# Retention's mean: taken out of the values instead of out of each head's result

## What was changed

The means of each token's values are taken per head by VectorE as soon as a value tile is in its banks (a sum, times -1/128, in a corner of the small tile `stat`), and ScalarE adds them as a bias when it copies the values out, in two copies of 128 columns in place of one of 256. The products with ones that took each head's mean, and the centring, are gone. Squares, sums of squares and norms move into the loop over heads, one or two heads behind the product; the gated forms of heads 0 and 1 move into it too, and those of heads 2 and 3 between the softplus steps.

```diff
@@ TensorE, loop over heads, behind the product with the values
                     full(mm, "retY", l, hd)
+                    if hd > 1:
+                        sum_squares(("ret", hd - 2), l, 1, T)
@@ TensorE, after the loop
-                def ret_mean(hd):
-                    pe.wait_ge(*event("ret_y", l, hd))
-                    ps = next_bank("retM", l, hd, until=("ret_centre", l, hd))
-                    full(pe.matmul(ps[:, 0:T], ones, y2(hd), start=True, stop=True), "retM", l, hd)
-
                 sb_scores(0)
                 sb_scores(1)
-                for hd in range(4):
-                    ret_mean(hd)
+                sum_squares(("ret", 2), l, 1, T)
                 gate_tile(12)
+                sum_squares(("ret", 3), l, 1, T)
                 sb_tail(0)
                 sb_tail(1)
                 sb_scores(2)
-                for hd in range(4):
-                    sum_squares(("ret", hd), l, 1, T)
                 sb_scores(3)
@@ ScalarE, projections
-                    elif name in ("rv", "sv"):
+                    elif name == "rv":
                         for t in range(2):
-                            copy_values(name, l, i, t, vals2[name][:, t, 256 * i:256 * i + 256], (name, l, i, t))
+                            act.wait_ge(*event("rv_mean", l, i, t))
+                            for a in range(2):
+                                head = slice(256 * i + P * a, 256 * i + P * a + P)
+                                ins = act.activation(vals2["rv"][:, t, head], bank(("rv", l, i, t))[:, P * a:P * a + P], ACT.Identity,
+                                                     bias=stat[:, 2 * i + t, a:a + 1])
+                            ins.then_inc(*signal("v_copied", "rv", l, i, t))
...
@@ ScalarE, loop over heads and after it
                     high_y(4 + hd)
+                    if hd:
+                        ret_square(hd - 1)
+                    if hd > 1:
+                        rms(("ret", hd - 2), l, P, P, T, ("gated", l, hd - 2))
                 gate_logistic(11)
...
-                def ret_square(hd):
-                    act.wait_ge(*event("ret_centre", l, hd))
-                    square(("ret", hd), l, 0, 1, y2(hd))
-
+                ret_square(3)
                 sb_softplus(0)
+                rms(("ret", 2), l, P, P, T, ("gated", l, 2))
                 sb_softplus(1)
-                ret_square(0)
-                ret_square(1)
                 gate_split(12)
                 gate_exp(12)
-                ret_square(2)
-                ret_square(3)
+                high_y(0)
+                rms(("ret", 3), l, P, P, T, ("gated", l, 3))
                 gate_logistic(12)
-                for hd in range(4):
-                    rms(("ret", hd), l, P, P, T, ("gated", l, hd))
                 sb_weight(0)
...
                 sb_softplus(3)
-                high_y(0)
                 high_y(1)
@@ VectorE, projections
+                    elif name == "rv":
+                        for t in range(2):
+                            means = stat[:, 2 * i + t, 0:2]
+                            dve.wait_ge(*event("psum_full", "rv", l, i, t))
+                            then(dve.tensor_reduce(means, bank(("rv", l, i, t))[:, 0:2 * P].rearrange("p (h e) -> p h e", h=2), AXX, ALU.add))
+                            dve.tensor_scalar(means, means, -1.0 / P, None, ALU.mult).then_inc(*signal("rv_mean", l, i, t))
@@ VectorE, loop over heads and after it
                         low_y(3 + hd)
+                    if hd > 2:
+                        ret_gated(hd - 3)
...
                 sb_logit(0)
                 sb_logit(1)
-                ret_centre(0)
-                ret_centre(1)
                 sb_softplus(0)
+                ret_gated(2)
                 sb_softplus(1)
-                ret_centre(2)
-                ret_centre(3)
                 gate_split(12)
                 gate_silu(12)
                 sb_tail(0)
                 sb_logit(2)
                 sb_tail(1)
                 gate_product(12)
-                for hd in range(4):
-                    ret_gated(hd)
+                low_y(0)
+                ret_gated(3)
                 sb_softplus(2)
...
                 sb_tail(2)
-                low_y(0)
                 low_y(1)
```

More of the change, by code:

```diff
@@ L1665, in _ @@
                             act.activation(delta[:, 3, :], delta[:, 2, :], ACT.Ln, bias=one).then_inc(*signal("dt_log", l))
-                    elif name in ("rv", "sv"):
+                    elif name == "rv":
                         for t in range(2):
-                            copy_values(name, l, i, t, vals2[name][:, t, 256 * i:256 * i + 256], (name, l, i, t))
+                            act.wait_ge(*event("rv_mean", l, i, t))
[4 more added lines that the diff above has]
+                            ins.then_inc(*signal("v_copied", "rv", l, i, t))
+                    elif name == "sv":
+                        for t in range(2):
+                            copy_values("sv", l, i, t, vals2["sv"][:, t, 256 * i:256 * i + 256], ("sv", l, i, t))
                 def gate_split(n):
@@ L1701, in _, with ret_square @@
                         square(("ssd", g), l, k, 2, y2(4 + 2 * g + k))
+                def ret_square(hd):
+                    act.wait_ge(*event("ret_y", l, hd))
+                    square(("ret", hd), l, 0, 1, y2(hd))
                 for hd in range(4):
@@ L2514, in _, with ret_gated @@
                 ssd_y(3)
+                def ret_gated(hd):
+                    dve.wait_ge(*event("rs", ("ret", hd), l))
+                    dve.wait_ge(*event("squared", ("ret", hd), l, 0))
+                    then(dve.tensor_tensor(y2(hd), y2(hd), given("rs", (("ret", hd), l))[:, 0:T], ALU.mult))
+                    dve.tensor_tensor(y2(hd), y2(hd), gate[:, hd, :], ALU.mult).then_inc(*signal("gated", l, hd))
                 for hd in range(5):
```

## What the kernel has to compute

```python
y = (y_intra + y_inter).reshape(b, s, h, dv).astype(jnp.float32)
mu = jnp.mean(y, axis=-1, keepdims=True)
var = jnp.mean(jnp.square(y - mu), axis=-1, keepdims=True)
y = (y - mu) * lax.rsqrt(var + NORM_EPS)
# later, in the layer:  y_ret = retention(q, k, v) * silu(ret_g)
```

## Baseline

| | |
|---|---|
| median of 3 runs | 2050.56 us (2047.15 to 2051.21) |
| the profiled execution | 2047.98 us, span 2046.0 us |
| PE busy | 1922.9 us (94%) |
| DVE busy | 1366.8 us (67%) |
| ACT busy | 921.2 us (45%) |
| projections, first layer of block two | about 1454 to 1562 us of the span |
| retention's loop, first layer | about 1607 to 1627 us |
| stick-breaking, first layer | about 1627 to 1658 us |
| the same in the second layer | some 305 us later |

### One profiled run, no edit

The page is one execution under the profiler, slowest core; times in us unless marked ns, Lnnn a source line. Parts: engine busy times, 40 slices in busy tenths (PEclk is TensorE's granted clock), DMA queues, the critical chain, the costliest instruction groups (busy, mean ns, idle before and its releaser), DMA issues.

```text
span 2046.0 us, 29608 instructions
## 1 busy us (share of the span) xinstructions
PE 1922.9 (94%) x11518; PEld 1604.7 (78%) x11518; DVE 1366.8 (67%) x2447; ACT 921.2 (45%) x1625; POOL 27.8 (1%) x56
## 2 busy tenths in 40 slices
PE   7999997999999999999998998999999989999987
PEld 3776553788878888887764798999999879999877
DVE  6665477778577777766567566666776755776764
ACT  3345365444442332345546555444444543444552
POOL 0000000000000000000000000000000000000000
PEclk9999998999999999999999999999999999999998
DMA  6331300454345455413140255454454324454323
GB/s 280 121 107 56 121 21 1 150 187 157 124 165 178 172 185 183 147 71 132 43 159 21 100 176 188 171 185 165 155 159 142 113 83 156 157 163 144 104 73 103
DMA packets 56473, 272.18 MB, mean 133 GB/s; under 512 B 6416, under 2 KB 7568, under 8 KB 39184
## 3 DMA queue, kind: packets, MB, share of 16 engines
q1 hardware_dynamic: 48848, 225.40, 32.3%
q0 software_dynamic: 7488, 44.90, 6.4%
HBM read 269.22 MB, written 1.05 MB: 132 GB/s over the span
## 4 chain that ended last, share of the span: by engine, by line
PE 71%; DVE 15%; ACT 7%; issue 4%; DMA 1%; SPq 0%; ACTq 0%; DVEq 0%
PE bank L534 17%; PE bank L536 17%; PE bank L535 17%; PE bank L867 2%; DVE small_lo L1861 2%; ACT w_parts L1355 2%; PE bank L875 2%; PE bank L685 2%; PE bank L570 1%; PE bank L1133 1%; PE bank L1135 1%; PE bank L1134 1%; DVE stat L1831 1%; PE bank L581 1%; PE bank L949 1%
## 5 line engine op out<-in xcount | busy, mean ns | idle before, releaser
L534 PE MATMUL bank<-h_hi,small_hi 128*128 128x256 f32 (+3 forms) x992 | 313.5, 316 | 12.4 <-DVE small_lo L1861 6.3
L536 PE MATMUL bank<-h_hi,small_lo 128*128 128x256 f32 (+3 forms) x992 | 303.0, 305 | 0.0
L535 PE MATMUL bank<-h_lo,small_hi 128*128 128x256 f32 (+3 forms) x992 | 302.8, 305 | 0.0
L1861 DVE TENSOR_TENSOR small_lo<-ring,small_hi 128x1024 fp32r<-128x1024 f32 (+2 forms) x196 | 227.3, 1172 | 102.2 <-ACT small_hi L1353 100.4
L1864 DVE TENSOR_TENSOR w_parts<-ring,w_parts 128x2048 fp32r<-128x2048 f32 x92 | 210.8, 2291 | 92.4 <-ACT w_parts L1355 92.4
L535 PE MATMUL bank<-h_parts,w_parts 128*128 128x256 f32 (+1 forms) x784 | 262.9, 335 | 0.0
L1355 ACT ACTIVATE w_parts<-ring 128x2048 fp32r<-128x2048 f32 x92 | 175.4, 1907 | 175.4 <-PE bank L536 175.4
L534 PE MATMUL bank<-b_parts,w_parts 128*128 128x256 f32 (+1 forms) x656 | 218.8, 334 | 1.8 <-DVE w_parts L1864 1.2
L535 PE MATMUL bank<-b_parts,w_parts 128*128 128x256 f32 (+1 forms) x656 | 217.9, 332 | 0.0
L536 PE MATMUL bank<-b_parts,w_parts 128*128 128x256 f32 (+1 forms) x656 | 217.8, 332 | 0.0
L534 PEld LDWEIGHTS bank<-h_hi,small_hi 128*128 128x128 f32 (+2 forms) x992 | 188.2, 190 | 27.8 <-issue 14.0
(11 more groups left out here) (290 smaller groups left out, 3816.9 us busy)
## 6 DMA issues: line engine op xcount, KB each, us to landing
ring<-in_w SPq DMA_DIRECT2D x204, 512.0 KB, 3.5
ring<-in_w SPq DMA_DIRECT2D x96, 1024.0 KB, 4.8
lowrank<-in_rows POOLq DMA_DIRECT2D x24, 1024.0 KB, 5.1
prob<-in_rows POOLq DMA_DIRECT2D x24, 512.0 KB, 3.8
wide<-in_ada SPq DMA_DIRECT2D x8, 1024.0 KB, 9.9
ring<-in_w SPq DMA_DIRECT2D x16, 288.0 KB, 2.8
lowrank<-in_bias POOLq DMA_DIRECT2D x2, 2048.0 KB, 10.2
x<-in_x SPq DMA_DIRECT2D x2, 1024.0 KB, 9.9
```

The lines of the kernel that those rows point to most:

```text
L534: pe.matmul(ps, w[0][:, k, :], hi, start=k == 0, stop=False)
L535: pe.matmul(ps, w[0][:, k, :], lo, start=False, stop=False)
L536: return pe.matmul(ps, w[1][:, k, :], hi, start=False, stop=k == nk - 1)
L1861: dve.tensor_tensor(small_lo[:, slot, 0:size], small[:, slot, 0:size], small_hi[:, pair, 0:size].bitcast(F32), ALU.subtract).then_inc(*sig ...
```

## Expected

The prediction took TensorE's queue to bound the kernel. Its terms, 4.6 + 0.3 + 0.9 = 5.8 us, moved the median of three runs, 2050.56, to 2056 us; the range was 2048.5 to 2061.

## On the chip

The edit hardly moved the run time (+0.39%).

The changed kernel takes 2055.36 us (median of 14 runs, 2049.18 to 2057.52), the kernel before beside it 2047.13 (14 runs); the ratio is 1.0039, 95% interval 1.0027 to 1.0051. The profiled execution took 2056.18 us, its span is 2054.2 at a mean granted clock of 0.977; before it was 2046.0 at 0.981. Slower, by some 8 us.

A forecast was written before the change was run, and what follows sets the result against it.

The forecast's parts named there:

- rival D: Stick-breaking stretch, both layers: the 3.2 us wait and two others lower the clock longer; 4 to 5 us more, 2061; chance 0.12.
- The mean in the ring: Projections: means delay the ring of splits and convolution, 1.75 us behind rv 1, 0.55 behind rv 0; +4.6 us, both layers.
- Rival A: Projections: the ring has play, the 4.6 us stay hidden and about 1 us remains, 2052; chance 0.17.
- The first window's waits: First layer's stick-breaking stretch: head 2's sum waits 0.65 us, first tail about 3.2, second 0.85 more.
- the bank's 2.08: First layer's stick-breaking stretch: TensorE's 2.08 us wait for a bank held by gate tile 12 goes.
- Rival C: Stick-breaking stretch: the first logit comes within 1 us of its old time, so the kernel gets faster, 2044 us; chance 0.08.
- the window's price: Stick-breaking stretch: removed products and moved squares, norms and gated forms cost 0.3 us in the first layer, 0.9 in the second.
- the +0.3 of the first layer: First layer's stick-breaking stretch: waits of 0.65, 2.6 and 0.85 us, less 1.74 of products and 2.08 of bank wait.
- the +0.9 of the second: Second layer's stick-breaking stretch: VectorE's list decides, 3.4 us late less 1.34, 1.6 and 0.2; +0.7, with later third scores +0.9.

The follow-up runs named there:

- late_means: The changed kernel with VectorE's sums of the values one weight tile later and ScalarE's copies two or three input tiles later; 2046.85 us, 0.9992 to the kernel before.
- Filled: The changed kernel with 15 extra products before the value tile behind rv 1 and 24 before the first tail's wait, both layers; 2052.42 us, 1.0015 to the kernel before.
- move_only: The changed kernel without any mean: values copied as before, no products with ones or centring, squares, norms and gated forms moved; 2047.80 us, 0.9996 to the kernel before.
- copies_only: The changed kernel without VectorE's sums, ScalarE's four half-width copies kept with a constant for the mean; 2048.23 us, 1.0001 to the kernel before.
- sums_sbuf: The changed kernel with ScalarE's old full copies, and VectorE's sums reading these copies, their result unused; 2047.93 us, 0.9998 to the kernel before.
- mean_only: The changed kernel with squares, sums of squares, norms and gated forms left at their old places; 2049.60 us, 1.0008 to the kernel before.
- late_plain: The changed kernel with later sums and copies of the values, and squares, norms and gated forms at their old places; 2045.68 us, 0.9989 to the kernel before.

## Afterwards

### Why the prediction came out as it did

The direction is right, and so is the mechanism in the projections. That the time came so near (2056 said, 2055.36 measured) is partly luck: the forecast set out from the median of three runs, 2050.56, which lay 3.4 us above the 2047.13 of the kernel before beside the changed one, and the change itself was 8.2 us by these medians and 6.7 in the account, where 5.8 were said. The sum counted waits less products, with the clock as it was. In the account these make 1.6 (6.01 - 4.38), and 5.1 is loss to the clock, which the forecast left to rival D; part of that loss stands in place of waits.

- *The mean in the ring: right.* 1.75 us behind rv 1 were said, 1.68 and 1.70 came; 0.55 behind rv 0, 0.53 came; the convolution's copy was put at 1484.8 and stands at 1484.72 once the 2.02 us by which rv 1 starts later are taken off. From the start of rv 0 to that of the last value tile (sv 1) the projections took 46.61 and 46.59 us before, 49.20 and 48.83 after: 4.8 us more, where 4.6 were said. The low stretch behind rv 1 in the first layer shows in this as 0.35 us, though it lost 1.71: the wait of 0.88 us before the next x tile, for one, went into it. The two-sum reduction takes 0.418 us (0.42 taken), a half-width copy 0.364 (0.36; the two rows it was read from differ by 0.103 us per 128 columns, not 0.107, and give 0.367). The Trainium skill ("ScalarE: Activation LUTs", section on what ACT_TABLE_LOAD costs) gives an estimate of 0.387 us for a half-width copy; the trace lies 6% below. Rival A is out: the waits came, and late_means gets them back to 0.17.
- *The first window's waits: right.* 0.65, about 3.2 and 0.85 were said; 0.60, 2.92 and 0.73 came, and the bank's 2.08 went. The first logit is 3.34 us later against the gate chunk; 3.4 was said. Rival C is out.
- *The failed term: the window's price, above all the +0.3 of the first layer.* It measured +1.12; the +0.9 of the second came as +1.01, but in other parts. Waits less products are -0.59 and -0.69 (1.74 us of products were said, 2.15 and 1.71 came), and 1.7 us more per layer are lost to the clock. The forecast kept the clock as it was. Rival D had named the mechanism, with 4 to 5 us; the trace shows three more low stretches of 1.7 us, one of them in the projections, where D did not look. Filled shows that they hang on the waits, and that without them the time is 3.3 us shorter, most of it in window 1.
- The Trainium skill ("TensorE: Matmul & The Clock Gate", Part 1) has the low clock as the default that activity lifts. The runs agree where work in place of a wait kept the clock at 1.00 in both stretches; behind the second layer's wait of 1.87 us the clock stayed at 1.00 without such work. By that rule D would have been the forecast, though its 2061 lies 5.6 us above the measured time.

**Open.** The changed kernel loses 3.42 us in window 1 in both of its profiles, and late_means, move_only, copies_only and sums_sbuf lose 1.70 or 1.71, behind the same wait of 2.92 or 2.93 us and with the same code in the window. The traces show one step more. These six profiles hold twelve such waits, one per layer. In six, the first window of the four variants and the second of the changed kernel's two profiles, the clock fell at the latest 0.5 us behind the wait's end; the second tail then waited 0.23 us or less, and 1.71 us were lost. In the other six it fell 1.0 to 1.3 us behind the end; the second tail waited 0.69 to 0.73 us, most of it within the low stretch, and five of the six lost 3.41 us there (the second layer of late_means 1.71). So the loss goes with when the clock falls. What sets that moment, the runs do not show.

The two parts of the change also seem to cost more together than one by one (7.5 us by the means over the runs; mean_only 2.1, move_only -0.1), but both of these contain the removed products. The four kernels that remove the products and copy the means out give a cleaner count: the move costs 5.5 us where the mean stands early (mean_only 2047.38, changed 2052.84) and 1.9 where it stands late (late_plain 2043.14, late_means 2045.08). The difference, 3.5 us with a 95% interval of 3.1 to either side, lies in the loss to the clock (4.6 and 0.6), not in the rest (0.8 and 1.4).

### What to carry to other kernels

Where two engines pass work to each other in a tight ring, the cost of an addition is the length of the hand-over it creates, not its busy time: half of it on either engine was free here, and the whole was free a few tiles later. A long wait on TensorE (1.85 and 2.92 us here) can have two prices, itself and the low clock behind it. Count both, but not the loss to the clock in full: where TensorE has to wait again soon, the slow stretch only fills that wait (0.3 to 0.4 of 1.71 us came back in two places, 2.79 of 3.42 in a third). Look for waits that a change makes longer even where the sum of waits and work stays even. Moving work earlier in an in-order list is a gain only if nothing that the bound engine waits for stands behind it.

### What the runs showed of the hardware

Work whose result nobody uses made the kernel faster: 24 products of 0.12 us in place of a wait held the granted clock at 1.00 through the next 5 us, where it was 0.50 without them. And the same wait of 2.9 us was followed by a loss of 1.7 us in some windows and of 3.4 in others, more where the clock fell later behind it; a wait of some 1.85 us in the projections was followed by one of 1.7 in the first layer of both profiles of the changed kernel and by none in the second. The length of a wait alone does not tell what the clock will cost.
